# Two attention steps change places in a hand-written order, and the sixteen output pieces are spread over the steps in another way

## The chip, the cores and the metric

The kernel runs on one core of a Trainium2 chip. The metric is the device time of one execution in microseconds (us). "Before" is the median of three runs, and one more execution was taken with the hardware profiler; every row below comes from that one.

## The reference, cut to what matters

The reference is a two-layer diffusion backbone. Both layers run 512 latent tokens; the first layer also updates 256 context tokens. Each layer normalises its tokens, projects them, lets four groups of heads attend, concatenates their outputs, multiplies by `w_out`, and then runs a mixture of experts. The change touches the attention alone:

```
a_lat, a_ctx = gqa_mixer(...)        # 4 query heads on 2 key heads
b_lat, b_ctx = na_mixer(...)         # 2-D neighbourhood + relative bias, and all context keys
c_lat, c_ctx_out = diff_mixer(...)   # softmax 1 - lam * softmax 2, then a norm per head
d_lat, d_ctx = mla_mixer(...)        # latent heads, 96 wide
x = x + g1 * (jnp.concatenate([a_lat, b_lat, c_lat, d_lat], axis=-1) @ w_out[l])
```

Every one of them is a softmax of scaled scores, multiplied by values. Latent queries see 768 keys (512 latent and 256 context); those of the neighbourhood group see a window and the context, which the kernel treats as 512 keys; context queries see 256 keys.

## The kernel before, in words

Tokens stand in tiles of 128: six tiles in layer 0 (four latent, numbers 0 to 3, and two of context), four in layer 1. For each tile the attention goes through ten **steps**, written out by hand in `STEPS`: four of the differential group ("d", 0 to 3) and two pairs of heads each of the grouped ("g"), neighbourhood ("n") and latent ("m") groups. Every step has two maps. TensorE computes both maps' scores into the PSUM areas S0 and S1 (`score`, L1416 to L1433), VectorE takes the row maxima (`maxima`, L2227 to L2250), ScalarE the exponentials with their row sums (`exps`, L1111). Scores of the next step may be written only when the exponentials of this one are done.

One step later TensorE transposes the probabilities into one PSUM area, PT (`product`, L1454 to L1463). A d step has one such product, because VectorE has first combined its two maps; a step of the other groups has two, here called its **pair**: `product(t, k, 0)`, which VectorE copies out of PT (L2279), and `product(t, k, 1)`, which ScalarE copies out (L1131). Both are written to the same columns of PT, so the second waits for VectorE's copy of the first. A 768-key product is six transposes, a 512-key one four, a 256-key one two; the second product of a pair and a few others carry one or two transposes more.

`JOBS` gives each product with the values (`values`, L1490) its place, an offset in steps from the start of its tile; `out_heads` (L2264) and `out_diff` (L1137 and L1138 on ScalarE, L2272 on VectorE) finish the heads. The second and the last latent step (numbers 5 and 9) start on TensorE with a small matmul that averages the squares ScalarE has just written for the differential group (L1416).

The output projection of a tile is 16 **pieces** (`out_piece`, L1513), each one head pair against 512 columns of `w_out`: pieces 0 to 7 make the first half of the row, 8 to 15 the second. They run while the next tile attends, and `PIECES` says which step issues which. Within a step TensorE's order is this (L1522 and on, shortened):

```
score(t, k)
if two and n < NS: product(tp, kp, 0)      # tile 0 only
if job: values(*job)
if two and n >= NS: product(tp, kp, 0)
for piece in pieces: out_piece(t - 1, piece)
if n in FAR_STEPS: mod_product(l, FAR_STEPS[n], B7)
if after: product(tp, kp, 1)
```

So from tile 1 on, the pieces of a step stand between the two products of the pair of the step before it, where that step has a pair; after a d step there is only one product, and the pieces stand ahead of it. Tile 0 has no pieces; instead it runs the last projection units (`nb_unit`, L1367) and four modulation products (`mod_product`, L1239) whose weights are loaded meanwhile; one load waits for the last projection unit, because it takes that unit's memory.

VectorE works in order too: in step k it takes the maxima of step k, then copies the first product of step k-1, then finishes heads and normalisers. Work on the residual row goes in between: `gated` (L2308) ahead of the maxima at steps 0 and 5, `h2_scale` (L2320) at the end of step 1, `h2_shift` (L2325) at the end of step 3, the last two from tile 2 on.

Of the kernel before, what the change touches and what calls it, by code (L numbers as in the profile page):

```python
# [113 lines left out]
REL_D = 64  # L114


STEPS = [("d", 0), ("g", 0), ("d", 1), ("n", 0), ("d", 2), ("m", 0), ("d", 3), ("n", 1), ("g", 1), ("m", 1)]
NS = len(STEPS)
FOUR_FROM = 4
FIRST_PRODUCT = [sum(1 if kind == "d" else 2 for kind, _ in STEPS[:k]) for k in range(NS + 1)]  # L120
NPROD = FIRST_PRODUCT[NS]


JOBS = {3: ("g", 0), 4: ("c", 0), 5: ("n", 0), 7: ("m", 0), 8: ("c", 1), 9: ("n", 1), 10: ("g", 1), 11: ("m", 1)}
CARRIERS = [("d", 3), ("m", 1)]
PIECES = {0: (0, 2), 1: (2, 3), 2: (3, 5), 3: (5, 6), 4: (6, 8), 6: (8, 11), 7: (11, 12), 8: (12, 14), 9: (14, 16)}
LAST_PIECES_FIRST = {0: (0, 1), 1: (3, 5)}
LAST_PIECES = {0: (1, 3)}
JOB_NO = {job: i for i, job in enumerate(JOBS.values())}
V_JOB_NO = {job: i for i, job in enumerate(job for job in JOBS.values() if job[0] != "c")}  # L130
NJ = len(JOBS)
JOB_V = {"g": (0, 128), "n": (128, 256), "c": (384, 512), "m": (640, 768)}
# [75 lines left out]
def program(nc, A, out):  # L208
# [16 lines left out]
    with ExitStack() as ctx:  # L225
# [318 lines left out]
        def first_tile(l):  # L544
            return T * l
# [5 lines left out]
        def t_buffer(k, m):  # L551

            kind, i = STEPS[k]
            if kind == "d":
# [3 lines left out]
        def job_at(l, n):  # L558

            for off, job in JOBS.items():  # L560
                t, rest = divmod(n - off, NS)
# [4 lines left out]
        def v_evacs(l, t, k):  # L566

            return V_EVACS * (first_tile(l) + t) + sum(kind != "d" for kind, _ in STEPS[:k])

        def scores_done(l, t, k):  # L570

            images = min(t, TL)
            extra = 2 * (TL * l + images) + (sum(kind == "n" for kind, _ in STEPS[:k]) if t < TL else 0)
            return 2 * (NS * (first_tile(l) + t) + k) + extra
# [26 lines left out]
        def on_four(t, k):  # L601

            return STEPS[k][0] == "d" and t < TL and (t > 0 or k >= FOUR_FROM)

# [623 lines left out]
        def _(pe):  # L1228
            pe.wait_ge(cs_ready, 3)
            for l in range(DEPTH):  # L1230
# [235 lines left out]
                def values(t, job):  # L1466
# [13 lines left out]
                    done = JOB_NO[job]  # L1480
                    pe.wait_ge(s["o_v"], V_JOBS * g(t) + sum(j[0] != "c" for j in list(JOBS.values())[:done]))
                    pe.wait_ge(s["o_s"], S_JOBS * g(t) + sum(j[0] == "c" for j in list(JOBS.values())[:done]))
                    v0 = {"g": V_A, "n": V_N + P * i, "c": V_D + P * i, "m": V_M + P * i}[kind]
# [38 lines left out]
                for n in range(NS * nt + 3):  # L1522
                    t, k = divmod(n, NS)
                    in_step = PIECES if t < nt else LAST_PIECES
                    pieces = range(*in_step[k]) if t and k in in_step else []
# [1299 lines left out]
```

## Time and profile before

| | |
|---|---|
| three runs, median (lowest to highest) | 1524.39 us (1523.89 to 1526.33) |
| the profiled execution, own time | 1525.45 us |
| its span in the trace | 1523.6 us |
| TensorE matmuls busy | 1467.4 us, 96% of the span |
| VectorE, ScalarE, GpSimd busy | 796.1, 396.3, 307.3 us |
| attention of layer 0, of layer 1 | about 235 to 549 us, about 1028 to 1264 us |

Times in the trace count from the start of the span. A row of a timeline gives the start, the duration, the engine, the line, the operation with what it writes and reads, how many instructions are merged into the row, and in brackets how long the engine stood idle before it and what released it. PE is TensorE's matmul side, DVE is VectorE, ACT is ScalarE. A product, a piece or a score appears as one or more rows; one float32 matmul of a piece or of the scores is recorded as two instructions, so "x4" in line L1513 is two pieces.

### The profile page before, as it was taken

The page shows a single profiled execution, that of the slowest core. Times are in us where ns is not written, and L with a number is a line of the kernel's source. Part 1 is how long each engine was busy: PE and PEld are TensorE (multiplying, and loading weights), DVE is VectorE, ACT ScalarE, POOL GpSimd, SP SyncE. Part 2 cuts the span into 40 slices and gives each one's busy share as a digit, 9 for nine tenths or more (in the row PEclk, how much of TensorE's full clock was granted, in tenths as well). Part 3 has the DMA queues.
Part 4 walks back from the last instruction along what each step waited for, and adds up shares of the span by engine and source line. Part 5 has one row for each costly group of instructions (what it writes and reads, how often), then busy time and mean ns, then how long its engine had stood idle before and what let it go on. Part 6 is the DMA issues. An engine that isn't in the chain of part 4 may idle for free.

```text
span 1523.6 us, 25055 instructions
## 1 busy us (share of the span) xinstructions
PE 1467.4 (96%) x9422; PEld 982.4 (64%) x9422; DVE 796.1 (52%) x1758; ACT 396.3 (26%) x895; POOL 307.3 (20%) x457
## 2 busy tenths in 40 slices
PE   5999999999999999999999999999999999999995
PEld 3655445766665568688788554556766667688782
DVE  2322533467686646664554753524667764743335
ACT  1322113445554520000000412113455541000001
POOL 0111101000000000365553121210000000355532
PEclk9999999999999999999999999999999999999998
DMA  9642113640011187799998843114811035599994
GB/s 356 210 166 111 56 34 98 203 172 15 29 42 42 43 294 261 263 331 357 364 354 339 287 177 137 66 53 133 283 40 43 15 105 202 201 324 335 348 345 171
DMA packets 105017, 282.00 MB, mean 185 GB/s; under 512 B 20100, under 2 KB 34476, under 8 KB 95416
## 3 DMA queue, kind: packets, MB, share of 16 engines
q1 hardware_dynamic: 92144, 259.52, 47.6%
q0 software_dynamic: 12192, 21.02, 3.7%
q8 instruction: 63, 1.03, 0.3%
q14 instruction: 34, 0.28, 0.1%
q10 hardware_dynamic: 584, 0.14, 0.0%
HBM read 259.44 MB, written 38.01 MB: 195 GB/s over the span
## 4 chain that ended last, share of the span: by engine, by line
PE 90%; DMA 3%; DVE 3%; issue 2%; ACT 1%; POOL 1%; SPq 0%; DVEq 0%; POOLq 0%; ACTq 0%
PE S L1343 19%; PE S L1730 17%; PE B L1513 9%; PE S L1741 8%; PE S L1433 6%; PE PT L1454 6%; PE B L1490 6%; PE B L1367 3%; DMA arena<-in_w_mod 2%; PE B L1239 2%; PE S L1367 2%; PE S L1597 1%; PE S L1420 1%; PE S L1604 1%; PE PT L1624 1%
## 5 line engine op out<-in xcount | busy, mean ns | idle before, releaser
L1343 PE MATMUL S<-arena 128*128 128x512 f32 (+3 forms) x768 | 295.8, 535 | 2.6 <-ACT arena L1001 2.6
L1730 PEld LDWEIGHTS S<-arena 128*128 128x128 f32 x2240 | 257.2, 193 | 19.4 <-issue 19.4
L1730 PE MATMUL S<-arena 128*128 128x128 f32 x2240 | 257.7, 276 | 2.7 <-DVE arena L2414 2.6
L1343 PEld LDWEIGHTS S<-arena 128*128 128x128 f32 x768 | 139.8, 190 | 122.7 <-issue 102.1
L1111 ACT ACTIVATE arena<-S,nmax 128x768 f32<-128x768 f32 (+1 forms) x200 | 155.0, 778 | 135.5 <-DVE nmax L2250 77.4
L1908 POOL DMA_INDIRECT arena<-h,arena x140 | 150.4, 1074 | 162.3 <-DVEq L2546 103.0
L1513 PE MATMUL B<-arena 128*128 128x512 f32 x320 | 153.7, 602 | 0.6 <-DVE arena L2308 0.5
L1454 PEld LDWEIGHTS PT<-cst,arena 128*128 128x128 f32 x768 | 87.0, 141 | 66.5 <-issue 51.8
L1741 PE MATMUL S<-arena 128*128 128x512 f32 x280 | 126.0, 592 | 0.0
L1454 PE MATMUL PT<-cst,arena 128*128 128x128 f32 x768 | 114.2, 278 | 7.0 <-issue 4.8
L1433 PE MATMUL S<-arena 64*128 64x256 f32 (+4 forms) x496 | 110.2, 464 | 0.5 <-ACT arena L1111 0.5
L1131 ACT ACTIVATE arena<-PT 128x768 f32<-128x768 f32 (+3 forms) x100 | 77.7, 777 | 115.9 <-PE PT L1457 65.2
L1164 ACT ACTIVATE arena<-S 128x256 f32<-128x256 f32 x35 | 13.4, 384 | 354.6 <-PE S L1730 328.6
L2250 DVE TENSOR_REDUCE nmax<-S 128x1 f32<-128x768 f32 (+1 forms) x112 | 82.2, 763 | 44.7 <-PE S L1433 44.6
L1490 PE MATMUL B<-arena 128*64 128x128 f32 x1536 | 101.5, 277 | 2.4 <-issue 2.1
L1490 PEld LDWEIGHTS B<-arena 128*64 128x64 f32 x1536 | 83.0, 136 | 31.1 <-issue 28.4
L1876 POOL TENSOR_TENSOR drs<-dvar,halfs 128x2 f32<-128x2 f32 x20 | 14.0, 700 | 419.6 <-DVE dvar L2235 419.6
L1741 PEld LDWEIGHTS S<-arena 128*128 128x128 f32 x280 | 50.5, 190 | 51.3 <-issue 51.3
L1513 PEld LDWEIGHTS B<-arena 128*128 128x128 f32 x320 | 54.3, 190 | 42.8 <-issue 41.3
L1433 PEld LDWEIGHTS S<-arena 64*128 64x128 f32 (+2 forms) x496 | 55.4, 187 | 37.1 <-issue 34.0
L2407 DVE STREAM_TRANSPOSE arena<-arena 128x1024 f32<-128x1024 f32 x34 | 69.2, 2037 | 18.1 <-DMA arena<-h,arena 17.7
L2662 DVE SCALAR_TENSOR_TENSOR arena<-S,arena 128x1024 f32<-128x1024 f32 x33 | 42.4, 1284 | 62.0 <-PE S L1741 50.1
(328 smaller groups left out, 1699.8 us busy)
## 6 DMA issues: line engine op xcount, KB each, us to landing
arena<-in_w_mod SPq DMA_DIRECT2D x24, 2048.0 KB, 10.6
arena<-in_moe_w_gate SPq DMA_DIRECT2D x35, 1024.0 KB
arena<-in_moe_w_up SPq DMA_DIRECT2D x35, 1024.0 KB
arena<-in_moe_w_down SPq DMA_DIRECT2D x35, 1024.0 KB
arena<-in_w_in SPq DMA_DIRECT2D x6, 2048.0 KB, 11.1
arena<-y SPq DMA_DIRECT2D x20, 512.0 KB, 5.0
arena<-mod SPq DMA_DIRECT2D x16, 512.0 KB, 7.1
arena<-in_tokens SPq DMA_DIRECT2D x12, 512.0 KB, 9.7
```

The costliest lines, as they stand in the source:

```text
L1111: act.activation(to, src, ACT.Exp, bias=nmax[:, 2 * k + m:2 * k + m + 1], accum_out=rsum[:, 2 * k + m:2 * k + m + 1]).then_inc(s["exp_done ...
L1131: act.activation(t_buffer(k, 1)[:, 0:width], PT[:, 0:width], ACT.Copy).then_inc(s["pt_s"], 1)
L1343: mm = pe.matmul(ubank[u % 4][:, c0:PANEL_W[p]], hT[:, k, t * P:(t + 1) * P], panel[p][:, k, c0:], start=k == 0, stop=k == KT - 1)
L1367: mm = pe.matmul(nb_bank(n)[:, 0:c1 - c0], panel[4][:, k, w0:w0 + P], hT[:, k, c0:c1], start=k == 0, stop=k == KT - 1)
L1433: mm = pe.matmul((S0, S1)[m][:, to + c0:to + c1], qk[rows, qs, cols], qk[rows, ks, key0:key0 + c1 - c0], start=True, stop=True)
L1454: tr = pe.transpose(PT[:, c0:c0 + P], p_buffer(k, m)[:, c0:c0 + P], ident)
L1490: mm = pe.matmul(B6[64 * m:64 * m + 64, 0:P], rows[:, 64 * m:64 * m + 64], bufs[m][:, j * P:j * P + P], start=j == 0, stop=j == nk // P - 1)
L1513: mm = pe.matmul(out_bank(l, t, c), OT[t % 2][:, j, :], wout[:, j, c * 512:(c + 1) * 512], start=at_ == 0, stop=at_ == KT - 1)
L1730: mm = pe.matmul(to, wgu[b][:, w, k * DE + h * P:k * DE + (h + 1) * P], XT[b][:, k, :], start=k == 0, stop=k == KT - 1)
L1741: mm = pe.matmul((S0, S1)[b][:, c * 512:(c + 1) * 512], hid[b][:, k * P:(k + 1) * P], wdn[b][:, k, c * 512:(c + 1) * 512], start=k == 0, s ...
L1908: pool.indirect_dma_start(out=xg[b][:, a * D // 4:(a + 1) * D // 4], out_offset=None, in_=h2_d[l].rearrange("t (f c) -> (t f) c", f=4), bo ...
L2250: dve.tensor_reduce(nmax[:, 2 * k + m:2 * k + m + 1], Sm[:, 0:nk], AX.X, ALU.max, negate=True).then_inc(s["neg_max"], 1)
```

## The change

Only three tables at the top of the file are edited. Step 3 of each tile becomes the first latent pair and step 5 the first neighbourhood pair, and their products with the values change places with them; the sixteen pieces, which were issued 2, 1, 2, 1, 2, 0, 3, 1, 2, 2 to a step, are issued 1, 2, 2, 2, 1, 1, 3, 2, 1, 1.

```diff
-STEPS = [("d", 0), ("g", 0), ("d", 1), ("n", 0), ("d", 2), ("m", 0), ("d", 3), ("n", 1), ("g", 1), ("m", 1)]
+STEPS = [("d", 0), ("g", 0), ("d", 1), ("m", 0), ("d", 2), ("n", 0), ("d", 3), ("n", 1), ("g", 1), ("m", 1)]
...
-JOBS = {3: ("g", 0), 4: ("c", 0), 5: ("n", 0), 7: ("m", 0), 8: ("c", 1), 9: ("n", 1), 10: ("g", 1), 11: ("m", 1)}
+JOBS = {3: ("g", 0), 4: ("c", 0), 5: ("m", 0), 7: ("n", 0), 8: ("c", 1), 9: ("n", 1), 10: ("g", 1), 11: ("m", 1)}
...
-PIECES = {0: (0, 2), 1: (2, 3), 2: (3, 5), 3: (5, 6), 4: (6, 8), 6: (8, 11), 7: (11, 12), 8: (12, 14), 9: (14, 16)}
+PIECES = {0: (0, 1), 1: (1, 3), 2: (3, 5), 3: (5, 7), 4: (7, 8), 5: (8, 9), 6: (9, 12), 7: (12, 14), 8: (14, 15), 9: (15, 16)}
```

`LAST_PIECES_FIRST` and `LAST_PIECES`, which place the pieces of the last tile, stay as they were.

## Rows read from the trace of the kernel before

**Rows 1.** The page: busy time by engine, and the chain that ended last.

```profile
PE 1467.4 (96%) x9422; PEld 982.4 (64%) x9422; DVE 796.1 (52%) x1758; ACT 396.3 (26%) x895; POOL 307.3 (20%) x457
...
PE 90%; DMA 3%; DVE 3%; issue 2%; ACT 1%; POOL 1%; SPq 0%; DVEq 0%; POOLq 0%; ACTq 0%
```

**Rows 2.** Busy time by stretch: latent tile 2 of layer 0, clock and DMA last.

```profile
364.70:417.40 52.70, 51.57 (x401) 33.71 (x400) 38.40 (x80) 28.48 (x56) 2.73 (x6) 1.00 0.09 31
```

**Rows 3.** Waits of TensorE before products, latent tiles 1 to 3 of layer 0 (total, times, longest).

```profile
PE PT L1454 <- issue: 1.2, 3, 0.5
```

**Rows 4.** Timeline, layer 0, tile 0, step 2: a pair with nothing between.

```profile
259.83 0.82 PE L1454 MATMUL PT<-cst,arena 128*128 128x128 f32 x6
...
260.69 0.96 DVE L2279 COPY arena<-PT 128x768 f32<-128x768 f32 x1 [5.90 <-PE PT L1454]
...
261.75 0.84 PE L1454 MATMUL PT<-cst,arena 128*128 128x128 f32 x6 [1.10 <-issue]
```

**Rows 5.** Timeline, layer 0, tile 2, step 9: a pair around two pieces.

```profile
414.10 0.87 PE L1454 MATMUL PT<-cst,arena 128*128 128x128 f32 x6
...
414.81 1.88 PE L1513 MATMUL B<-arena 128*128 128x512 f32 x4
...
415.01 0.96 DVE L2279 COPY arena<-PT 128x768 f32<-128x768 f32 x1 [0.87 <-PE PT L1454]
...
416.53 0.82 PE L1454 MATMUL PT<-cst,arena 128*128 128x128 f32 x6
```

**Rows 6.** Timeline, step 2 of tile 1 (first row) and of tile 2 (others).

```profile
326.97 0.85 PE L1454 MATMUL PT<-cst,arena 128*128 128x128 f32 x6 [0.15 <-issue]
...
375.65 1.28 DVE L2320 SCALAR_TENSOR_TENSOR arena<-arena,h2s 128x1024 f32<-128x1024 f32 x1
...
379.63 0.85 PE L1454 MATMUL PT<-cst,arena 128*128 128x128 f32 x6 [0.52 <-issue]
```

**Rows 7.** Timeline, tile 2, step 3 (three rows) and step 5 into 6.

```profile
380.51 1.13 PE L1433 MATMUL S<-arena 64*128 64x256 f32 x8
...
381.64 1.53 PE L1490 MATMUL B<-arena 128*64 128x128 f32 x24
...
384.19 0.20 ACT L1111 ACTIVATION_READ_ACCUMULATOR arena<-S,nmax 128x1 f32 x1
...
390.15 2.83 PE L1433 MATMUL S<-arena 96*128 96x512 f32 x8
...
393.93 0.88 PE L1454 MATMUL PT<-cst,arena 128*128 128x128 f32 x6
...
394.80 0.19 ACT L1111 ACTIVATION_READ_ACCUMULATOR arena<-S,nmax 128x1 f32 x1
...
395.05 0.59 PE L1420 MATMUL S<-arena 32*128 32x384 f32 x2 [0.24 <-ACT arena L1111]
```

**Rows 8.** Timeline, tile 2, step 8 into step 9.

```profile
407.42 0.66 PE L1454 MATMUL PT<-cst,arena 128*128 128x128 f32 x4
...
408.72 0.34 DVE L2272 SCALAR_TENSOR_TENSOR arena<-arena,subg 128x128 f32<-128x128 f32 x1
...
409.33 0.27 ACT L1138 ACTIVATE arena<-B 128x128 f32<-128x128 f32 x1
...
410.17 0.28 PE L1416 MATMUL S<-cst,arena 128*128 128x2 f32 x2
```

**Rows 9.** TensorE's timeline, tile 0 of layer 0 (two rows), of layer 1 (one).

```profile
295.72 1.96 PE L1239 MATMUL B<-arena,cs 128*32 128x128 f32 x64 [1.54 <-DMA arena<-in_w_mod]
...
309.64 1.95 PE L1239 MATMUL B<-arena,cs 128*32 128x128 f32 x64 [1.44 <-DMA arena<-in_w_mod]
...
1091.44 1.95 PE L1239 MATMUL B<-arena,cs 128*32 128x128 f32 x64
```

**Rows 10.** Loads of the modulation weights in tile 0 of layer 1.

```profile
L665 SPq DMA_DIRECT2D arena<-in_w_mod x4: 540/576/596, 1034.4 to 1075.4; - x4
...
DMA to landing us min/median/max: 8.8/10.3/15.5
```

## The prediction, made before the changed kernel was run

> **What bounds the kernel now.** I read the page first. TensorE is busy for 96% of the span, and the chain that ended last lies on it for 90% [rows 1]. So the other engines count only where they make TensorE wait, and the next view was its waits. In latent tiles 1 to 3 of layer 0 they are few: the largest group, three waits and 1.2 us in all, one a tile, stands before the second product of a pair [rows 3]. The busy time by stretch gives the frame: a latent tile takes 52.7 us, of which matmuls are recorded for 51.57, at a granted clock of 1.00 [rows 2]. About one us a tile is all that a better order could win there, and six tiles have this form (1 to 3 in each layer). The change takes no matmul away, so the question is only which gaps it closes and which it opens. For that I went through TensorE's timeline step by step, with VectorE and ScalarE beside it.
>
> **What a gap between the two products of a pair costs.** Both products go through PT, so the second waits for VectorE's copy of the first. Tile 0 shows this with no cover: the first product starts at 259.83, the copy at 260.69, the second at 261.75 [rows 4], a spacing of 1.92 us. This is the least that a 768-key pair can have. With two pieces between, the same spacing is 416.53 - 414.10 = 2.43 us and no wait is recorded: six transposes take 414.81 - 414.10 = 0.71, two pieces 416.53 - 414.81 = 1.72, which is 0.86 a piece [rows 5]. The copy is through with half a microsecond to spare.
>
> **The change, part by part.**
>
> *One piece instead of two.* Counting the new table against the order within a step, the steps that follow a pair are 0, 2, 4, 6, 8 and 9. Their pieces were 2, 2, 2, 3, 2, 2 and become 1, 2, 1, 3, 1, 1. The pieces taken out go to steps 1, 3, 5 and 7, which follow a d step, where no second product waits. At steps 0, 4 and 9 the pair has 768 keys (m1, now m0, g1). The natural spacing with one piece is 0.71 + 0.86 = 1.57, the least is 1.92, so TensorE stands 0.35 us at each. Bounds: from below, the copy's recorded duration alone against a piece, 0.96 - 0.86 = 0.10; from above, the copy of step 9 starts 0.91 after the product [rows 5], lasts 0.96, and 0.10 passes until the transposes (261.75 less 260.69 and 0.96 [rows 4]), 1.97, so 0.40. I take 0.35, because it is a start-to-start distance of the same two instructions. Three such gaps make 1.05 us a tile.
>
> The row shows 1.92 us where the recorded durations of product and copy would give less. The Trainium skill, Perfetto Trace Analysis, section "Per-instruction lifecycle: what the profiler-reported window actually captures", says that waiting for a semaphore and its propagation lie outside the recorded window, and that a matmul's end is a model. By the row a gap is 0.35; by durations alone it would be 0.10 and the whole sum about 4.5 us (18 gaps of 0.25) smaller. The spacing in the row decides.
>
> *Step 8.* Its pair (n1) has 512 keys, and its copy is shorter, so one piece nearly covers it. But step 9 begins on TensorE with the small matmul that needs ScalarE's squares. These follow VectorE's finish of the first differential heads (408.72 to 409.06), and end at 409.33 + 0.27 = 409.60 [rows 8]. Today TensorE comes to it at 410.17 [rows 8]; without one piece it would come at 409.31, and must wait until about 409.66: 0.35 us. Behind that matmul stand all of m1's scores. What is kept of the piece's time is therefore 0.51, as at the other gaps.
>
> *The first latent pair gets its cover.* Today m0 is step 5: its scores, 2.83 us long, are followed only by the short product with n0's values and d2's single product, no piece. The exponentials end at 394.80 + 0.19 = 394.99, and the scores of d3 start at 395.05 [rows 7]. d2's six transposes began at 393.93 and need 0.71, so the gap is 0.41 by starts, 0.24 as recorded; I count 0.35. As step 3, m0 is followed by g0's values (1.53 [rows 7]), two pieces and d1's product, 1.72 + 0.71 more, and its exponentials are hidden. n0, in its place, needs 384.39 - 380.51 = 3.9 us from its first score to its last exponential, and is covered by 1.13 of scores, 1.53 of m0's values (as many matmuls as g0's), a piece and d2's product, 4.2 us [rows 5, 7]. `gated` runs on VectorE right ahead of n0's maxima and takes some 0.2 of the difference. Of the 0.35 part comes back: ScalarE used that wait to empty PT of d2; now n0's exponentials and d2's product end together, and the next product waits for this copy about 0.2 us longer. I count a gain of 0.15 (0 to 0.35).
>
> *The second piece in step 1.* At step 2 VectorE is late today in tiles 2 and 3: `h2_scale` runs from 375.65 to 376.93, the maxima of d1 and then the copy come behind it, and g0's second product waits 0.52; in tile 1, which has no `h2_scale`, it waits 0.15 [rows 6]. With one piece more in step 1, d1's scores come 0.86 later and `h2_scale` is over by then, so tiles 2 and 3 wait as tile 1 does: 0.37 won. `h2_shift`, at the end of step 3, is covered by m0's long step in the same way.
>
> *A tile.* Tile 1: 1.05 + 0.35 - 0.15 = +1.25. Tiles 2 and 3: 1.25 - 0.37 = +0.88. A layer: 1.25 + 2 x 0.88 = 3.0; two layers: +6.0 us.
>
> *Context tiles.* Their pairs have 256 keys and a shorter copy, so one piece covers them. Only step 0 of the first still has the 768-key pair of tile 3: 0.35. Their other steps gain and lose some tenths; I take +0.4 for both (-0.4 to +1).
>
> *Tile 0 of layer 0.* No pieces, but the swap moves two loads. The tenth modulation weights are loaded into memory that the last projection unit frees, in step 5, and TensorE already waits for them (1.54) and for the next (1.44) [rows 9]. With m0 ahead of this unit instead of n0, its pair has four transposes more, twice: 0.88 - 0.66 = 0.22 each by the rows for six and four [rows 7, 8], +0.45. What is saved after it only lengthens the waits. So +0.45.
>
> *Tile 0 of layer 1.* The last load is issued at 1075.4, lands at most 15.5 later [rows 10], at 1090.9, and is used at 1091.44 [rows 9] without a recorded wait: 0.5 to spare. The loads of that queue wait for projection units and products that come 1.2 to 1.8 later, because m0's scores (2.83) replace n0's (1.13) [rows 7] before them and step 5 gives some back, so it lands near 1092.4; I take +1.0 (0.3 to 1.6). No copy, wait or DMA is added anywhere else; the order of heads in the output row and the four tables behind it only follow. n0's bias and shifted values are wanted two steps later than today, which costs nothing.
>
> **Sum.** 6.0 + 0.4 + 0.45 + 1.0 = +7.9 us. The profiled execution took 1525.45 (span 1523.6, 1.85 outside it); it would take 1533.3. It lies 1.06 above the median of the runs, 1524.39; on that scale the sum is 1532.3, and I say 1532.5. From TensorE's end of the attention the delay passes on whole: it stays 96% busy, and no later wait of its own could swallow 8 us.
>
> **The rivals.**
>
> 1. *Gaps as small as the durations say.* With 0.10 at the three gaps and at step 8, and the whole 0.35 won at m0, tile 1 comes to +0.05 and tiles 2 and 3 to -0.32: -1.2 in all. With +1.45 of the two first tiles and +0.1 of the context the kernel is level, near 1524.7. For it: the copy is recorded at 0.96, and a piece at 0.86. Against it: the uncovered pair, 1.92 [rows 4].
> 2. *Faster: even cover closes every gap of a tile.* A latent tile lasts 52.7 - 51.57 = 1.13 us longer than its matmuls [rows 2]. If spreading the pieces closed all of it and opened nothing, six tiles would win 6.8, less 1.45 in the first tiles: 1519.0. It decides once it is worth 0.75 a tile, (3.05 + 1.45) / 6. For it: every step now has a piece. Against it: a piece between a d step's scores and its single product hides no copy that is waited for, and the pairs that need two have one.
> 3. *Slower still: n0's exponentials come late.* VectorE at step 5 runs the end of step 4, `gated`, then n0's maxima. If these start 0.4 to 0.8 later than I reckon, d3 waits for them, and six tiles add 2.4 to 4.8: 1535 to 1537. It decides once the chain is over 4.2 us; I have it at 4.1, which is close.
>
> **Chances.** My forecast (+3.5 to +10) 0.70; rival 3, 0.12; rival 1, 0.13; rival 2, 0.05. A measurement of this kernel tells a change from none at about 0.2%, 3 us. So faster 0.05, within 0.2% 0.13, slower 0.82. The range reaches from 1527.0, where the gaps are half of what I take, to 1537.0, the end of rival 3.
>
> **What the profile after would show.** A spacing near 1.92 us between the two products at steps 0, 4 and 9, with a wait of 0.3 to 0.4 recorded in the second, on all six tiles; the small matmul of step 9 waiting for ScalarE; no wait for exponentials before d3's scores, and 0.15 instead of 0.52 at step 2; latent tiles of about 53.5 us; the two DMA waits in tile 0 of layer 0 still there, and one new in layer 1. I am wrong if one piece is followed by the second product without a wait, or if latent tiles stay under 52.8 us.

## The result and the profile after

The first comparison gave 1537.81 us (median of 4 executions, 1534.81 to 1539.75) against 1524.16 (4 executions, 1523.89 to 1526.33): slower, ratio 1.0085 [1.0062, 1.0107]. The direction was forecast. The time lies 0.8 us above the upper end of the range, and the move is 13.65 us where 7.9 were summed.

The profiled execution took 1535.97 us, with a span of 1534.1. First the page: busy times by engine, and the chain that ended last (before: [rows 1]).

```profile
PE 1473.6 (96%) x9422; PEld 981.8 (64%) x9422; DVE 795.3 (52%) x1758; ACT 396.8 (26%) x895; POOL 307.3 (20%) x457
...
PE 89%; DMA 5%; DVE 2%; issue 2%; ACT 1%; SPq 0%; POOL 0%; DVEq 0%; POOLq 0%; ACTq 0%
```

TensorE runs the same 9422 matmuls, and is the bound as before. Next the busy time of latent tile 2 of layer 0, from the first score of its step 0 to that of the next tile (before: [rows 2]), and TensorE's waits in latent tiles 1 to 3 of layer 0 (total, times, longest; before: [rows 3]).

```profile
366.21:419.96 53.75, 52.29 (x399) 33.39 (x398) 38.27 (x80) 28.47 (x56) 2.73 (x6) 1.00 0.08 31
```

```profile
PE PT L1454 <- issue: 2.6, 12, 0.2
```

The tile is 1.1 us longer at the same granted clock of 1.00, and the waits before products have become twelve, four in each tile (steps 0, 2, 4 and 9). The timeline of tile 2 (TensorE, and the rows of VectorE and ScalarE that it waits for) shows them: step 2, the second product of step 4, n0's first score and last exponential (step 5, which still begins with the small matmul), the scores of d3 and the product behind them, steps 8 to 9, and the pair of step 9.

```profile
381.18 0.85 PE L1454 MATMUL PT<-cst,arena 128*128 128x128 f32 x6 [0.15 <-issue]
...
393.08 0.85 PE L1454 MATMUL PT<-cst,arena 128*128 128x128 f32 x6 [0.24 <-issue]
...
394.08 1.13 PE L1433 MATMUL S<-arena 64*128 64x256 f32 x8
...
397.57 0.82 PE L1454 MATMUL PT<-cst,arena 128*128 128x128 f32 x6
...
397.83 0.20 ACT L1111 ACTIVATION_READ_ACCUMULATOR arena<-S,nmax 128x1 f32 x1
...
398.32 0.59 PE L1420 MATMUL S<-arena 32*128 32x384 f32 x2
...
398.42 0.81 ACT L1131 ACTIVATE arena<-PT 128x768 f32<-128x768 f32 x1 [0.40 <-PE PT L1454]
...
399.38 0.63 PE L1454 MATMUL PT<-cst,arena 128*128 128x128 f32 x4
...
411.27 1.02 PE L1513 MATMUL B<-arena 128*128 128x512 f32 x2
...
412.26 0.63 PE L1454 MATMUL PT<-cst,arena 128*128 128x128 f32 x4
...
412.69 0.27 ACT L1138 ACTIVATE arena<-B 128x128 f32<-128x128 f32 x1
412.73 0.27 PE L1457 MATMUL PT<-cst,arena 128*128 128x128 f32 x1
...
413.10 0.35 PE L1416 MATMUL S<-cst,arena 128*128 128x2 f32 x2
...
417.10 0.88 PE L1454 MATMUL PT<-cst,arena 128*128 128x128 f32 x6
417.81 1.02 PE L1513 MATMUL B<-arena 128*128 128x512 f32 x2
...
418.01 0.96 DVE L2279 COPY arena<-PT 128x768 f32<-128x768 f32 x1 [0.87 <-PE PT L1454]
...
419.07 0.84 PE L1454 MATMUL PT<-cst,arena 128*128 128x128 f32 x6 [0.24 <-issue]
```

With one piece the two products of step 9 are 419.07 - 417.10 = 1.97 us apart (two pieces: 2.43 [rows 5]), and the copy ends at 418.97, 0.10 before the second. The wait is recorded as 0.24; by starts it is 1.97 - 0.71 - 0.86 = 0.40. The small matmul of step 9 starts 0.14 after ScalarE's square ends. Step 2 waits 0.15 where tile 2 waited 0.52 [rows 6], and the scores of d3 wait for nothing [rows 7].

The length of each step of a latent tile, from its first score to the next step's, is the same in all profiled executions of the two kernels to 0.05 us; tile 1 of layer 0, worked out from the first rows of the steps:

| step | 0 | 1 | 2 | 3 | 4 | 5 | 6 | 7 | 8 | 9 | tile |
|---|---|---|---|---|---|---|---|---|---|---|---|
| before | 6.09 | 4.66 | 4.67 | 4.30 | 5.19 | 5.04 | 5.01 | 4.41 | 5.71 | 7.21 | 52.29 |
| after | 5.66 | 5.52 | 4.57 | 6.71 | 5.19 | 4.45 | 4.74 | 4.77 | 5.28 | 6.85 | 53.74 |

Tiles 2 and 3 differ from tile 1 only in step 2 of before (5.03), so they grow from 52.65 to 53.74.

In tile 0 the loads of modulation weights are waited for as follows: layer 0 (two rows, before [rows 9]) and layer 1 (two rows, new).

```profile
296.00 1.95 PE L1239 MATMUL B<-arena,cs 128*32 128x128 f32 x64 [1.66 <-DMA arena<-in_w_mod]
...
309.67 1.96 PE L1239 MATMUL B<-arena,cs 128*32 128x128 f32 x64 [1.20 <-DMA arena<-in_w_mod]
...
1086.41 1.95 PE L1239 MATMUL B<-arena,cs 128*32 128x128 f32 x64 [0.76 <-DMA arena<-in_w_mod]
...
1099.47 1.95 PE L1239 MATMUL B<-arena,cs 128*32 128x128 f32 x64 [0.59 <-DMA arena<-in_w_mod]
```

### The profile page after: what moved, and what is told of

Same layout as the page of the kernel before. It is cut to its first block, busy times and chain, and to the rows that moved or that the text cites. A ratio compares the mean times of both kernels' runs of the same rounds, so it can differ in the third digit from the quotient of the medians.

```text
span 1534.1 us, 25051 instructions
## 1 busy us (share of the span) xinstructions
PE 1473.6 (96%) x9422; PEld 981.8 (64%) x9422; DVE 795.3 (52%) x1758; ACT 396.8 (26%) x895; POOL 307.3 (20%) x457
## 4 chain that ended last, share of the span: by engine, by line
PE 89%; DMA 5%; DVE 2%; issue 2%; ACT 1%; SPq 0%; POOL 0%; DVEq 0%; POOLq 0%; ACTq 0%
PE S L1343 18%; PE S L1730 16%; PE B L1513 9%; PE S L1741 8%; PE PT L1454 6%; PE S L1433 6%; PE B L1490 6%; DMA arena<-in_w_mod 3%; PE B L1367 3%; PE B L1239 2%; PE S L1367 2%; PE S L1597 1%; PE S L1420 1%; PE S L1604 1%; PE PT L1624 1%
## 5 line engine op out<-in xcount | busy, mean ns | idle before, releaser
L1343 PE MATMUL S<-arena 128*128 128x512 f32 (+3 forms) x768 | 296.0, 535 | 2.8 <-ACT arena L1001 2.8
L1730 PEld LDWEIGHTS S<-arena 128*128 128x128 f32 x2240 | 257.1, 193 | 19.0 <-issue 19.0
L1730 PE MATMUL S<-arena 128*128 128x128 f32 x2240 | 257.5, 276 | 2.4 <-DVE arena L2414 2.4
L1343 PEld LDWEIGHTS S<-arena 128*128 128x128 f32 x768 | 139.8, 190 | 123.2 <-issue 102.1
```

What stands on the lines that cost most here:

```text
L1343: mm = pe.matmul(ubank[u % 4][:, c0:PANEL_W[p]], hT[:, k, t * P:(t + 1) * P], panel[p][:, k, c0:], start=k == 0, stop=k == KT - 1)
L1730: mm = pe.matmul(to, wgu[b][:, w, k * DE + h * P:k * DE + (h + 1) * P], XT[b][:, k, :], start=k == 0, stop=k == KT - 1)
```

## The experiments

Theory A: all of the loss is hand-overs of PT between TensorE and VectorE in the attention (a second product that waits until VectorE has copied the first), and the rest of the 13.65 us is the spread of executions. Theory B: the changed kernel loses some 4 us more outside the attention. In the tables, "attention" is the time from the first score of a layer's tile 0 to the last transposes of its attention, both layers together. A ratio is to the kernel before, measured along with the version, with a 95% interval in brackets.

**The spread, and where it lies.** The changed kernel is run twice more, and the kernel before once against itself; nothing is edited.

> The changed kernel once more. Theory A (all of the loss is hand-overs between TensorE and VectorE in the attention): executions scatter round 1535 us, 10 to 11 us above before. Theory B (on top of about 10 us of hand-overs, some executions lose 4 us more outside the attention, with a lower mean granted clock): two groups, near 1535 and near 1539.7, the upper one at a mean clock of 0.990 against 0.994.

> The changed kernel a third time. Theory A: latent tiles of 53.74 again, attention 8.5 to 9.1 us longer than before, median 8 to 11 us above the kernel before on the same chip (ratio 1.0055 to 1.007), so that the 13.65 us of the first comparison is 9 us of attention and some 4 us of the spread of executions. Theory B: the median lies again 13 us above before (ratio 1.0085), with longer stretches between the layers or after the attention in each execution.

> The kernel before once more, as its own control. Theory A (all of the change's loss is hand-overs of PT between TensorE and VectorE in the attention): ratio 1.000 within 0.2%, the executions spread over 5 to 6 us, the steps of a latent tile as before to 0.05 us (52.3 for tile 1, 52.65 for tiles 2 and 3), and what differs between executions lies outside the attention, in the stretch between the layers or in the tail. Theory B (the changed kernel loses some 4 us outside the attention that the kernel before never loses): the kernel before stays within 2 us of 1524 in all its executions.

| | median, us | executions | ratio | start of attention | attention, layer 0 | between | attention, layer 1 | to the end |
|---|---|---|---|---|---|---|---|---|
| before (profiled) | 1524.16 | 4 | | 237.0 | 306.2 | 485.3 | 229.2 | 265.9 |
| before again | 1526.75 | 12 | 0.9999 [0.9988, 1.0010] | 238.5 | 305.4 | 485.1 | 229.2 | 267.1 |
| after | 1537.81 | 4 | 1.0085 [1.0062, 1.0107] | 237.4 | 310.1 | 487.6 | 234.4 | 264.7 |
| after again | 1535.75 | 5 | 1.0060 [1.0046, 1.0075] | 238.6 | 310.7 | 485.3 | 233.2 | 266.3 |
| after, third | 1533.55 | 6 | 1.0058 [1.0041, 1.0076] | 237.2 | 310.3 | 485.4 | 233.4 | 265.3 |

Latent tiles were 52.3, 52.65, 52.65 and 53.74, 53.74, 53.74 in each. The attention grows by 8.3 to 9.9 us, 9.0 between the means (535.0 and 544.0). Outside it nothing is longer throughout: the 487.6 between the layers came once in three. In all, 82 executions of the kernel before have the median 1526.26 (1523.15 to 1532.23), and 15 of the changed one 1535.75 (1533.24 to 1539.75): 9.5 us, 0.62%. The four of the first comparison were 2.1 us below the one median and 2.1 above the other, and 9.5 + 2.1 + 2.1 = 13.7. Theory B falls.

**One half of the change at a time.** `steps_only` has the new order with the old pieces, `pieces_only` the old order with the new pieces.

```diff
 steps_only, against before
-STEPS = [..., ("n", 0), ("d", 2), ("m", 0), ...]
+STEPS = [..., ("m", 0), ("d", 2), ("n", 0), ...]
-JOBS = {..., 5: ("n", 0), 7: ("m", 0), ...}
+JOBS = {..., 5: ("m", 0), 7: ("n", 0), ...}
 pieces_only, against before: pieces in steps 0 to 9
-2, 1, 2, 1, 2, 0, 3, 1, 2, 2
+1, 2, 2, 2, 1, 1, 3, 2, 1, 1
```

> The two steps exchange places, the pieces stay 2, 1, 2, 1, 2, 0, 3, 1, 2, 2. Theory A: no wait between the products of a pair at steps 0, 4 and 9; step 5 is now n0 without a piece, and d3's scores wait about 0.7 us for its exponentials, as in tile 0 of layer 1 of the changed kernel; a latent tile 52.9 us, and with 1.5 us in tile 0 of layer 1 about 1527.5 us. Theory B: the same plus up to 4 us in some executions.

> The pieces 1, 2, 2, 2, 1, 1, 3, 2, 1, 1, the steps in the old order. Theory A: waits of about 0.24 us recorded (0.4 by starts) between the products of the pairs at steps 0 and 9, less at step 4, whose pair now has 512 keys, 0.35 at the small matmul of step 9; 0.15 instead of 0.52 at step 2; a latent tile about 53.3 us, tile 0 unchanged; about 1529.5 us. Theory B: the same plus up to 4 us in some executions.

| | ratio | tile 1 | tiles 2, 3 | attention |
|---|---|---|---|---|
| steps_only | 1.0028 [1.0016, 1.0039] | 52.63 | 52.83, 53.00 | 538.1 |
| pieces_only | 1.0057 [1.0043, 1.0072] | 53.71 | 53.70 | 543.5 |

The pieces alone make a latent tile of 53.71, against 53.74 for the whole change. That is 0.4 more than expected. TensorE's waits in tiles 1 to 3 of `pieces_only` are again those before products, three a tile (the pair of step 4 has 512 keys there):

```profile
PE PT L1454 <- issue: 1.9, 9, 0.2
```

So on top of the new pieces the exchange adds only 0.03 to 0.04 a tile. On top of the old ones it adds 0.2 to 0.35, though steps 4 and 6 keep two and three pieces: step 5 has none, and, as expected, the scores of d3 wait longer for n0's exponentials than they waited for m0's (0.24 [rows 7]). Timeline of tile 2 of `steps_only`, step 6 (first row), and step 7 into 8, which is wanted below:

```profile
396.28 0.59 PE L1420 MATMUL S<-arena 32*128 32x384 f32 x2 [0.57 <-ACT arena L1111]
...
400.86 1.13 PE L1433 MATMUL S<-arena 64*128 64x256 f32 x8
...
404.84 1.56 PE L1433 MATMUL S<-arena 64*128 64x512 f32 x8
```

**Does the exchange cost by itself?** `new_pieces` leaves the old order and moves single pieces with two kept behind each 768-key pair; `swap_two` has the new order and two pieces behind each such pair.

```diff
 new_pieces, against before (old order): 2, 2, 2, 1, 1, 1, 2, 1, 2, 2
 swap_two, against after (new order)
-1, 2, 2, 2, 1, 1, 3, 2, 1, 1
+2, 1, 2, 1, 2, 1, 2, 1, 2, 2
```

> The steps in the old order, the pieces 2, 2, 2, 1, 1, 1, 2, 1, 2, 2: every 768-key pair keeps two pieces, step 1 gets a second one and step 5 its first. Theory A: the waits at step 2 (0.52 to 0.15) and before d3's scores shrink, a small one of 0.1 opens in the 512-key pair at step 4; a latent tile 52.2 us, 1522 to 1523 us, so 1 to 2 us faster than before. Theory B: the same, unless any shift of the attention brings the slower group of executions, then up to 1527.

> The two first pairs exchanged as in the change, with two pieces behind each 768-key pair (2, 1, 2, 1, 2, 1, 2, 1, 2, 2 by step). Theory A (the pieces make the loss, the exchange none of it): steps of 6.1, 4.7, 4.9, 5.85, 5.6, 4.45, 4.1, 4.05, 5.7, 7.2, a latent tile of 52.7, no wait before the second products of steps 0, 4 and 9, and only the load of layer 1's first tile stays: +0.5 to +1.5 us, about 1527 against 1526 for before. Rival (the exchange costs by itself, since `gated` holds n0's maxima and the scores of d3 wait): a tile of 53.2 or more and a recorded wait before d3's scores, +3 us or more.

Both missed. `new_pieces`: 1.0014 [1.0004, 1.0025], tiles of 52.74. Step 4, with one piece, loses little (5.19 to 4.49), but step 6, from three pieces to two, gives back 0.31 of 0.86 only (5.01 to 4.70): its m0 pair stands behind d3's scores, and VectorE takes d3's maxima before the copy. `swap_two`: 1.0016 [1.0006, 1.0026], tiles of 52.80, 53.10, 53.16, attention 538.1 (+3.1). The products keep the waits of before, but another is new; timeline of tile 2, step 7 into 8:

```profile
402.91 1.13 PE L1433 MATMUL S<-arena 64*128 64x256 f32 x8
403.07 1.02 DVE L2293 SCALAR_TENSOR_TENSOR arena<-arena,ratio 128x768 f32<-128x768 f32 x1
403.97 1.09 PE L1490 MATMUL B<-arena 128*64 128x128 f32 x16
405.00 1.13 PE L1513 MATMUL B<-arena 128*128 128x512 f32 x2
...
407.00 0.20 ACT L1111 ACTIVATION_READ_ACCUMULATOR arena<-S,nmax 128x1 f32 x1
...
407.25 1.56 PE L1433 MATMUL S<-arena 64*128 64x512 f32 x8 [0.36 <-ACT arena L1111]
```

After the exchange step 7 covers n1's exponentials with n0's values, 16 matmuls in 1.09, instead of m0's, 24 in 1.53, and g1's scores wait 0.36 for them. The number of pieces in step 6 has a part in it. With two, n1's scores begin at 402.91, while VectorE combines d3's maps until 403.07 + 1.02 = 404.09, and its maxima come late. `steps_only` has three pieces in step 6 and the same single one in step 7: there g1's scores come 404.84 - 400.86 = 3.98 after n1's, instead of 407.25 - 402.91 = 4.34, and no wait is recorded. So with the old number of pieces the exchange does cost: before d3's scores, the place that the rival named, where step 5 has no piece, and before g1's where step 6 gives one up for step 5. The changed kernel has one piece in step 5, three in step 6 and two in step 7, and neither wait is recorded.

**Is it VectorE's copy?** `third_copy` is the changed kernel with a third of the copy.

```diff
-dve.tensor_copy(PTa[:, 0:nk], PT[:, 0:nk])
+w = 256 if t and t < TL and nk == 768 else nk
+dve.tensor_copy(PTa[:, 0:w], PT[:, 0:w])
```

> The changed kernel, but in latent tiles 1 to 3 VectorE copies only 256 of the 768 columns of a first product (the rest of that buffer is stale, so the output is not the reference's); all matmuls stay. Theory A (at steps 0, 4 and 9 the second product waits for this copy): the copy falls from 0.96 to about 0.4 us, the spacing of the two products with one piece from 1.97 to about 1.57, step 0 from 5.66 to about 5.25, step 9 from 6.85 to about 6.45, a latent tile from 53.74 to about 52.6, and the kernel loses 6 to 7 of its 9 us. Step 8 stays near 5.28, for its pair has 512 keys. Rival (TensorE is late there for another reason, ScalarE's exponentials or the pieces themselves): the tile stays at 53.7.

Timeline of tile 2, step 9:

```profile
414.66 0.88 PE L1454 MATMUL PT<-cst,arena 128*128 128x128 f32 x6
415.37 1.02 PE L1513 MATMUL B<-arena 128*128 128x512 f32 x2
...
415.57 0.42 DVE L2280 COPY arena<-PT 128x256 f32<-128x256 f32 x1 [0.87 <-PE PT L1454]
...
416.23 0.82 PE L1454 MATMUL PT<-cst,arena 128*128 128x128 f32 x6
```

The same matmuls stand 416.23 - 414.66 = 1.57 apart, without a wait: 0.71 and one piece. Step 9 is 6.43, step 0 (tiles 2 and 3) 5.23, step 2 4.23, step 4 4.77, each 0.34 to 0.43 less, step 8 unchanged at 5.28; tiles of 52.55, 52.11 and 52.12, and an attention of 534.0, under that of before. The cause is shown for steps 0, 4 and 9: the second product waits for this copy. (The attention falls below that of before because the copy is shorter at step 2 too, which is 4.23 here and 4.67 to 5.03 before.) For step 8 it is not shown in this way: its two costs are read from rows alone, and no run separates them. The whole kernel took 1590.55 us, ratio 1.0417, but the loss lies outside the attention: the stale columns change what the router sees, and the expert stage had more to do (2624 matmuls of line L1730, busy for 302.6 us, against 2240 and 257.5 in the changed kernel). So this run is read from the attention alone.

**What does no piece at all give?** `none_nine` moves both pieces of step 9 to step 1 in the kernel before (2, 3, 2, 1, 2, 0, 3, 1, 2, 0).

> The kernel before with both pieces of step 9 moved to step 1 (2, 3, 2, 1, 2, 0, 3, 1, 2, 0). Theory A: the spacing of the two products of step 9 is what the copy needs, 1.95 us, whether one piece stands there or none, so the step shortens from 7.21 to about 6.75 only, no less than with one piece (6.85), while step 1 grows by both pieces, 4.66 to 6.38: a latent tile of about 53.5, +6 us in the whole. Rival (the wait is a cost of a piece, not of the copy): step 9 falls to 5.6 and the tile stays at 52.7.

Timeline of tile 2, step 4 (three rows) and step 9 (three rows):

```profile
396.25 0.66 PE L1454 MATMUL PT<-cst,arena 128*128 128x128 f32 x4
...
399.19 0.68 DVE L2308 TENSOR_TENSOR arena<-B,arena 128x512 f32<-128x512 f32 x1
...
399.93 3.78 PE L1513 MATMUL B<-arena 128*128 128x512 f32 x4 [3.02 <-DVE arena L2308]
...
429.42 0.87 PE L1454 MATMUL PT<-cst,arena 128*128 128x128 f32 x6
...
430.33 0.96 DVE L2279 COPY arena<-PT 128x768 f32<-128x768 f32 x1 [0.87 <-PE PT L1454]
...
431.39 0.85 PE L1454 MATMUL PT<-cst,arena 128*128 128x128 f32 x6 [1.10 <-ACT arena L1111]
```

Step 9 did as theory A said: 1.97 apart with no piece as with one, the wait now 1.10 (put down to ScalarE, but it is VectorE's copy that ends at 431.29), and the step 6.78 against 6.85. The rest I had overlooked. Two more pieces in step 1 push the ninth into step 4, and this one needs `gated` (L2308), which VectorE runs only at the start of step 5: 3.0 us of waiting in each latent tile of layer 0, 1575 us in all, ratio 1.0308 [1.0286, 1.0331].

**Versions to beat the kernel before.** `three_two` moves a piece from step 4 to step 2; `own_table` keeps the old table for context tiles; `own_table_b` moves the piece of step 3 to step 5 as well.

```diff
-PIECES: 2, 1, 2, 1, 2, 0, 3, 1, 2, 2
+PIECES: 2, 1, 3, 1, 1, 0, 3, 1, 2, 2    (own_table_b: 2, 1, 3, 0, 1, 1, 3, 1, 2, 2)
-in_step = PIECES if t < nt else LAST_PIECES
+in_step = (PIECES if t < TL else CONTEXT_PIECES) if t < nt else LAST_PIECES    (not in three_two)
```

> The kernel before with one piece moved from step 4 to step 2 (2, 1, 3, 1, 1, 0, 3, 1, 2, 2). Theory A: step 2 loses its wait (0.52 recorded in tiles 2 and 3, 0.15 in tile 1) since three pieces outlast VectorE's copy, step 4 opens one of 0.2 to 0.4 as its pair has one piece: a latent tile 0.1 to 0.35 shorter in tiles 2 and 3 and level in tile 1, about 1 us in the whole, not to be told from no change by the clock alone. Rival (a piece costs the same wherever it stands): tiles as before, 52.3 and 52.65.

> A version to beat the kernel before: its steps, pieces 2, 1, 3, 1, 1, 0, 3, 1, 2, 2 in latent tiles, and its own table (2, 1, 2, 1, 2, 0, 3, 1, 2, 2) kept for context tiles, where the three pieces of step 2 lost 1.1 us. By the steps measured: latent tiles of 52.11 instead of 52.29, 52.65 and 52.66, context tiles as before, -2.4 us over both layers, about 0.15%. If a context tile behind a latent tile of another table loses again, about -1.4 us.

> The same with the piece of step 3 moved to step 5 in latent tiles (2, 1, 3, 0, 1, 1, 3, 1, 2, 2), where the scores of d3 wait 0.24 for the exponentials. Theory A: step 3 loses the whole piece, 4.30 to 3.44, step 5 gains 0.6 only (5.04 to 5.63), step 6 up to 0.2: a latent tile of 52.0 or a little less, -3 us against the kernel before. Rival (VectorE's shifted values at the end of step 3 are then late for step 4): step 4 grows by 0.3 or more and nothing is won against the other table.

| | median, us | ratio | latent tiles | context tile 1 | attention |
|---|---|---|---|---|---|
| three_two | 1524.77 | 0.9987 [0.9977, 0.9996] | 52.10, 52.12, 52.18 | 36.56 | 533.9 |
| own_table | 1523.63 | 0.9982 [0.9970, 0.9994] | 52.10, 52.11, 52.18 | 35.98 | 532.8 |
| own_table_b | 1555.26 | 1.0183 [1.0165, 1.0200] | 57.13, 55.84, 57.52 | 35.98 | 563.0 |

`three_two` shortens the attention by 1.1 us, about the 1 us expected, but by another path: its latent tiles win 0.2 to 0.5 each, more than expected, and its context tiles lose 1.1 of it. `own_table` has the lowest time, 0.18% below before, and an attention 2.2 us shorter (2.4 expected); its interval overlaps that of `three_two`, and what sets the two apart is the context tiles. Timeline of its tile 2, step 2 (two rows) and step 4 (two rows); line numbers are one higher here:

```profile
378.52 2.74 PE L1514 MATMUL B<-arena 128*128 128x512 f32 x6
381.10 0.82 PE L1455 MATMUL PT<-cst,arena 128*128 128x128 f32 x6
...
389.18 1.02 PE L1514 MATMUL B<-arena 128*128 128x512 f32 x2
390.17 0.63 PE L1455 MATMUL PT<-cst,arena 128*128 128x128 f32 x4
```

Three pieces outlast `h2_scale`, the maxima and the copy in step 2, where 0.52 was waited [rows 6]; the pair of step 4 has 512 keys, and one piece is nearly enough. `own_table_b` fell as no theory had it. Timeline of tile 2, steps 5 and 6:

```profile
399.92 1.13 PE L1514 MATMUL B<-arena 128*128 128x512 f32 x2
...
401.18 0.69 DVE L2309 TENSOR_TENSOR arena<-B,arena 128x512 f32<-128x512 f32 x1 [4.23 <-PE B L1514]
...
401.85 1.82 DVE L2251 TENSOR_REDUCE nmax<-S 128x1 f32<-128x768 f32 x2
...
404.77 0.59 PE L1421 MATMUL S<-arena 32*128 32x384 f32 x2 [3.07 <-ACT arena L1112]
```

The eighth piece now stands in step 5. `gated`, ahead of m0's maxima on VectorE, waits for it, the exponentials come late, and d3's scores wait 3.07. With `none_nine` this gives the table's limits: eight pieces by the end of step 4, the ninth from step 5 on. The changed table keeps both.

## Why the prediction was right in its mechanism and wrong in its size

| term | forecast | measured |
|---|---|---|
| steps 0, 8 and 9, one piece less each | 0.35, 0.35, 0.35 | 0.43, 0.43, 0.50 |
| steps 3 to 7 (gap at step 4, cover of m0) | +0.20 | 25.86 - 23.95 - 1.72 = +0.19 |
| step 2, tile 1; tiles 2 and 3 | 0; -0.37 | -0.10; -0.46 |
| six latent tiles | +6.0 | +7.3 |
| context tiles | +0.4 | +0.6 |
| tile 0 of layer 0 | +0.45 | -0.35 to +1.1 |
| tile 0 of layer 1 | +1.0 | +0.3 to +1.5 |
| sum | +7.9 | 8.3 to 9.9, 9.0 between the means |

*Right.* The pair's spacing is what the copy allows; d3's wait went; step 2 of tiles 2 and 3 fell to tile 1's; step 9's small matmul waits for ScalarE; a load of layer 1 is waited for, in two executions of three, though it is that of the third product (0.76 and 0.50) and only once that of the last, which I had named. The Trainium skill, Perfetto Trace Analysis, section "Per-instruction lifecycle: what the profiler-reported window actually captures", places waiting for a semaphore and its propagation outside the recorded window. The trace agrees: the wait stands in no row, and 0.10 us pass from the end of the copy's row to the second product. By starts the wait is 0.40, and it is recorded as 0.24, less than the 0.3 to 0.4 that I named, because the piece before it is recorded with 1.02 where pieces follow each other every 0.86. The level rival 1, which summed recorded durations, falls, and so does rival 2: two small gaps closed, but five opened (the three pairs, step 8, and the 0.20 told below), and the tile grew. Rival 3 too: from n0's first score to the end of its last exponential pass 398.03 - 394.08 = 3.95 us, and d3's scores come after 398.32 - 394.08 = 4.24.

*Wrong, first step: "One piece instead of two" and "Step 8", the size of a gap.* I took 0.35 from tile 0. In the tiles with pieces it is 0.40 by starts, my upper bound, since the copy starts 0.91 after the product there. At step 8 two costs add: the 512-key copy is 0.13 longer than one piece (412.26 - 411.27 = 0.99 against 0.86), and the small matmul comes 0.26 late (413.10 - 412.73 = 0.37 against 0.11). In step 9, behind the late matmul, the scores start 0.08 later after it. Together 1.36 instead of 1.05 a tile, 1.9 us over six.

*Right in its terms: steps 3 to 7.* The gap in m0's pair at step 4 is again 0.40 by starts (the second product, at 393.08, comes 1.97 after the first, at 391.11; forecast 0.35). The scores of d3 come 398.32 - 397.57 = 0.75 after d2's product, and before they came 395.05 - 393.93 = 1.12 after it [rows 7]: 0.37 won, forecast 0.35. The next product comes 399.38 - 398.32 = 1.06 after d3's first score, just after ScalarE has emptied PT of d2 (398.42 + 0.81 = 399.23); before it came 395.91 - 395.05 = 0.86 after, as this row of tile 2 shows:

```profile
395.91 0.87 PE L1454 MATMUL PT<-cst,arena 128*128 128x128 f32 x6
```

That is 0.20 lost, as forecast. The three make +0.23, and the steps measure +0.19. What I did not see is that n0's shorter values can leave g1's scores waiting (0.36 in `swap_two`); in the changed kernel this does not come about.

*Wrong, second step: "Sum" and the range.* I set +7.9 on a median of three executions, and the range, 1527.0 to 1537.0, was made of mechanisms alone and gave nothing for the spread between executions, which is 9.1 us in 82 executions of the kernel before and 6.5 us in 15 of the changed one. From 1532.5 to 1537.81 there are 5.3 us: 1.1 is the attention's sum, 1.9 that the kernel before lies at 1526.26 rather than 1524.39, 2.1 that the four executions lay above the changed kernel's own median; 0.2 is left. Between the medians of all executions the move is 9.5 us, which lies inside the +3.5 to +10 that I gave; it is the four of the first comparison, above their kernel's median, that carried the time over the end of the range. What makes an execution longer or shorter stays open: the five profiled ones of the two kernels differ by up to 1.6 us ahead of the attention, 2.5 between the layers, 2.4 behind it, and 1.2 in a tile 0, and no experiment separated these. Of the 2.5 between the layers about 1.9 stand in that one trace as longer waits of TensorE (before L1264 1.3 us instead of 0.2, for the load of `h` 1.3 instead of 0.8, before L1343 1.0 instead of 0.7).

## What to carry to other kernels

Filler work between two users of one buffer is worth its time up to the hand-over's length and nothing beyond: read that length start to start in the same stage (1.97 us here), and give each pair the least filler that reaches it, not an equal share. Where the copying engine has other work first, as VectorE has the maxima at steps 2 and 6, this work belongs to the length. Before moving filler, list what its own position releases on the other engines (here the eighth and ninth piece and `gated`): two tables that ignored it lost 29 and 49 us in all. And a forecast of 0.5% needs the spread of executions in its range, from more than three of them.

## What the runs showed of the hardware

TensorE at the 2.4 GHz level (granted clock 1.00) ran two pieces, recorded as four matmuls, in 1.88 us [rows 5]; after its 3.02 us wait in `none_nine` the same four took 3.78. Busy time by stretch around it (granted clock third from the end):

```profile
396.00:398.00 2.00, 0.91 (x10) 0.50 (x6) 1.58 (x3) 2.00 (x6) 0.00 (x0) 1.00 0.56 231
398.00:400.00 2.00, 0.07 (x1) 0.07 (x1) 1.84 (x3) 0.10 (x1) 0.00 (x0) 0.82 0.54 133
400.00:402.00 2.00, 2.00 (x3) 0.97 (x4) 0.00 (x0) 0.00 (x0) 0.00 (x0) 0.50 0.32 129
...
406.00:408.00 2.00, 2.00 (x8) 1.12 (x6) 0.96 (x2) 0.00 (x0) 0.70 (x1) 0.97 0.00 0
```

The granted clock fell in the stretch of the wait, then stood at 0.50, the 1.2 GHz level, though TensorE was busy throughout, and was back at 0.97 in the last stretch. Step 4 of tile 2 is 10.75 long there instead of 5.19, so the wait of 3.02 cost 2.5 more behind it, and step 5 another 0.76 (5.80 instead of 5.04). A wait of this length does not always do it: in `own_table_b` the wait of 3.07 in tile 2 was followed by a clock of 1.00, and one of 3.04 in tile 1 by 0.50 (first row tile 1, second row tile 2):

```profile
350.00:352.00 2.00, 2.00 (x4) 0.87 (x3) 1.72 (x5) 1.14 (x4) 0.00 (x0) 0.50 0.00 0
...
406.00:408.00 2.00, 2.00 (x9) 1.11 (x8) 2.00 (x3) 1.21 (x3) 0.00 (x0) 1.00 0.00 0
```

What sets the two apart is not shown. The waits of 0.4 us in the changed kernel left the clock at 1.00.
